# An encoder layer in three passes: gates as seven block products, scores on half-height tiles

**Profile.** How to read it: one execution, slowest core, us unless ns; L and a number is a source line. 1 busy time by engine, 2 the same in 40 slices (tenths; PEclk the granted TensorE clock), 3 DMA queues, 4 the chain that set the end, 5 groups by cost and what they waited for, 6 DMA issues and landing times.

```text
span 4371.1 us, 75157 instructions; the slowest of 8 cores (4348.0 to 4371.1 us)
## 1 busy us (share of the span) xinstructions
PE 4257.7 (97%) x23488; PEld 2056.3 (47%) x23488; DVE 2705.7 (62%) x3992; ACT 1817.8 (42%) x3048; POOL 1508.6 (35%) x2155
## 2 busy tenths in 40 slices
PE   6899999999999999999999999999999999999998
PEld 3454454555455455555544444444444444444444
DVE  5455555555555555555555777676767677776767
ACT  5344444444444444444433342424242423334242
POOL 2013343333343333333323332424242423324242
PEclk9999999999999999999999999999999999999999
DMA  9978878888777778788756565656656566656564
GB/s 224 191 221 242 239 250 250 251 251 252 244 248 242 241 246 247 245 242 246 235 203 219 185 223 179 227 180 226 214 186 214 188 222 193 212 187 223 178 227 150
DMA packets 495729, 966.08 MB, mean 221 GB/s; under 512 B 262384, under 2 KB 355696, under 8 KB 459504
## 3 DMA queue, kind: packets, MB, share of 16 engines
q1 hardware_dynamic: 428880, 759.91, 55.8%
q0 software_dynamic: 66464, 201.35, 14.9%
HBM read 786.68 MB, written 149.82 MB: 214 GB/s over the span
## 4 chain that ended last, share of the span: by engine, by line
PE 80%; issue 5%; DMA 5%; DVE 3%; POOL 2%; ACT 2%; SPq 1%; another core or an unknown queue 0%; ACTq 0%; DVEq 0%; POOLq 0%
PE ps L1041 60%; PE ps L1154 15%; PE ps L1168 3%; DMA sb_wst<-w_fi 3%; PE ps L1183 2%; DVE sb_xw L1419 1%; ACT sb_xnf L1219 1%; POOL sb_wot L991 1%; DMA sb_wst<-w_fd 1%; POOL sb_st L976 1%; POOL sb_mx L982 1%; ACT sb_pexp L1302 1%; DVE sb_xnf L1346 0%; DMA sb_mx<-x 0%; SPq L936 0%
## 5 line engine op out<-in xcount | busy, mean ns | idle before, releaser
L1041 PE MATMUL ps<-sb_xnT,sb_ring 128*128 128x512 bf16 (+2 forms) x5952 | 1334.3, 375 | 21.6 <-ACT sb_qT L1248 9.0
L1041 PE MATMUL ps<-sb_fx,sb_ring 128*128 128x512 bf16 x6160 | 1336.8, 380 | 18.5 <-ACT sb_m4c L1276 11.8
L1041 PEld LDWEIGHTS ps<-sb_fx,sb_ring 128*128 128x128 bf16 x6160 | 602.0, 98 | 751.8 <-issue 30.9
L1041 PEld LDWEIGHTS ps<-sb_xnT,sb_ring 128*128 128x128 bf16 x5952 | 569.1, 98 | 650.9 <-issue 45.8
L1508 DVE TENSOR_TENSOR sb_pexp<-sb_pexp,sb_er 128x1024 bf16<-128x1024 bf16 x340 | 251.2, 739 | 539.0 <-ACT sb_pexp L1295 348.8
L991 POOL TENSOR_TENSOR sb_wot<-sb_wst 128x128 bf16<-128x128 f32 x660 | 328.0, 522 | 556.1 <-DMA sb_wst<-w_fi 378.0
L1002 POOL TENSOR_TENSOR sb_m4c<-sb_m4c,sb_m5c 128x512 f32<-128x512 f32 x220 | 279.0, 1268 | 611.0 <-ACT sb_m5c L1278 610.6
L1154 PE MATMUL ps<-sb_ring,sb_hT 128*128 128x512 bf16 x2200 | 478.1, 379 | 0.0
L972 POOL TENSOR_SCALAR sb_st<-sb_st 128x1 f32<-128x1 f32 x244 | 46.4, 190 | 1109.6 <-ACT sb_junk L1219 598.1
L1436 DVE TENSOR_TENSOR ps<-ps,sb_m4c 128x512 f32<-128x512 f32 x220 | 153.8, 699 | 410.2 <-POOL sb_m1c L1005 340.6
L1259 ACT ACTIVATE sb_tmp<-ps,sb_bg 128x512 f32<-128x512 f32 x320 | 219.6, 687 | 348.2 <-PE ps L1041 347.9
(11 more groups left out here) (115 smaller groups left out, 5138.8 us busy)
## 6 DMA issues: line engine op xcount, KB each, us to landing
sb_ring<-s_win SPq DMA_DIRECT2D x195, 1024.0 KB, 8.9
sb_ring<-s_w SPq DMA_DIRECT2D x220, 896.0 KB, 5.5
sb_ring<-s_wd SPq DMA_DIRECT2D x70, 768.0 KB, 5.5
sb_ring<-s_wd SPq DMA_DIRECT2D x70, 640.0 KB, 4.2
sb_ring<-s_wbr SPq DMA_DIRECT2D x40, 1024.0 KB, 10.3
sb_ring<-s_wout SPq DMA_DIRECT2D x40, 1024.0 KB, 7.1
s_x<-sb_xw POOLq DMA_DIRECT2D x80, 512.0 KB, 7.1
sb_xr<-s_x POOLq DMA_DIRECT2D x80, 512.0 KB, 4.2
```

The lines of the kernel that those rows point to most:

```text
L1041: ins = handle.matmul(out_ap, l, m, start=(start and k == 0), stop=(stop and k == n - 1), skip_group_check=not (start and stop))
```

**Timings so far.**

| | us |
|---|---|
| median of 3 runs | 4370.44 (4368.36 to 4370.94) |
| profiled execution | 4372.64 |
| its span on the slowest core | 4371.1 |
| spans of the 8 cores | 4348.0 to 4371.1 |
| TensorE busy | 4257.7 (97%) |
| VectorE busy | 2705.7 (62%) |
| ScalarE busy | 1817.8 (42%) |
| GpSimd busy | 1508.6 (35%) |

**Task.**

```
xn = rms_norm(x)                                    # (L, 1024)
q, k, v, u, bg, cg, gl = split(xn @ w_in)           # 6 x 512 columns, gl: 2 x 1024
a = neighbourhood_attention(q, k, v, rpb)           # 8 heads x 64, 8 rows x 16 columns of a 64-wide grid
c = bg * conv3_depthwise(cg * u)                    # 512 channels
g_a, g_c = split(sigmoid(gl + b_gate))
x = x + (g_a * (a @ w_attn_branch) + g_c * (c @ w_conv_branch)) @ w_out
h = rms_norm(x) @ w_ffn_in                          # 2 x 2816 columns
x = x + (silu(h_gate) * h_up) @ w_ffn_down
y = rms_norm(x)
```

**Change tried.**

- Pass one: only q, k, v, u, Bg, Cg, attention and convolution. Their six weight groups stay in the ring (now six slots). The normed and transposed input, the attention output and the convolution output go to DRAM.
- Pass two, on 1024 tokens: the gate projection as seven block products of 512 tokens x 512 features x 128 columns, with tanh on the four combined results; branches; output projection. Its inputs come back from DRAM, the attention output through transposing DMAs.
- Pass three: the feed-forward as before.
- The scores: before, q was stored twice with the other head's half zeroed, and one 128-row matmul made two heads (256 columns). Now each head has a matmul of 64 rows and 128 columns, the two heads of a pair on the two halves of the array and in different PSUM banks.
- Weight sums are made in 41 pieces of 128x2048 inputs (132 of 128x512 before), laid out by the host. The early tiles are 10 instead of 14.

```
-PREP_FROM, PREP_TURNS = 140, 8
-N_PREP = 4 * NF + 4 * NK
+RESIDENT = (1, 2, 3, 5, 0, 4)
+PREP_FROM, PREP_TURNS = 62, 10
+N_PREP = 8 + NF + NK
...
+            elif b < NB:
+                units = self.bg_units(b) + self.q_units(b + 1) + self.z_units(b + 2)
+                if b < NB - 1:
+                    units += self.k_units(b + 2) + self.v_units(b + 2)
+                extras = self.pre_extras(b + 3) + [(0.2, lambda: self.put("cspill", b))]
...
+            self.weave(units, self.attn_chunks(b), extras=extras, behind=2)
...
+        self.mix_loads(0)
...
+        for s in range(NB // 2):
+            self.mix_pass(s)
+        for h in range(2):
+            for i in range(4):
+                self.put("fxload", 0, h, i)
+        for k in range(5):
+            self.put("fxsum", 0, k)
...
+    def mix_pass(self, s):
...
+        gate(0)
+        self.tick()
+        for c in range(1, 8):
+            gate(c)
+            self.tick()
+            branches(c - 1)
+            self.tick()
+        branches(7)
+        if s + 1 < self.NB // 2:
+            self.mix_loads(s + 1)
...
-                    wg = weights(wu)[:, :].rearrange("p (k u j w) -> p k j u w", k=8, j=2, u=2)
-                    xt = normed(b)
-                    pe.wait_ge(*vacant(t))
-                    group(bank_at(t), [(wg[:, kc, c % 2, u, :], xt[:, kc, :]) for kc in range(8)]).then_inc(filled(t), 1)
+            def seven(w4, parts, ts):
+                for m in (4, 5, 1, 2, 3, 7, 6):
+                    t = ts[m]
+                    pe.wait_ge(*vacant(t))
+                    group(bank_at(t), [(w4[:, kc, m - 1, :], parts[:, A_PART[m - 1], kc, :]) for kc in range(4)],
+                          start=m not in (2, 3, 7), stop=True).then_inc(filled(t), 1)
...
                     for hc in range(4):
-                        oap = bank(SB0 + hc // 2).rearrange("p (a g q) -> p a g q", a=2, g=2)[:, hc % 2, :, 128 - nq:128]
-                        ins = handle.matmul(oap, kT[kb % 3][:, hc, ki * 128:(ki + 1) * 128], qT[:, hc, :, q0:q0 + nq],
-                                            start=(hc % 2 == 0), stop=True, skip_group_check=True)
+                        for hh in range(2):
+                            half_rows = slice(64 * hh, 64 * hh + 64)
+                            oap = bank(SB0 + hh)[:, hc * 128 + 128 - nq:hc * 128 + 128]
+                            ins = handle.matmul(oap, kT[kb % 3][half_rows, hc, ki * 128:(ki + 1) * 128],
+                                                qT[b % 2][half_rows, hc, q0:q0 + nq],
+                                                start=(hc == 0), stop=True, skip_group_check=True)
...
+                elif name == "gate7":
...
+                    handle.tensor_tensor(out=bank_at(ts[7]), in0=bank_at(ts[7]), in1=m4c[p], op=ALU.add).then_inc(first_gate, 1)
...
+                    handle.tensor_tensor(out=m1c[p], in0=bank_at(ts[3]), in1=m1c[p], op=ALU.add).then_inc(emptied(ts[3]), 1)
...
+                    handle.tensor_tensor(out=m1c[p], in0=m1c[p], in1=bank_at(ts[2]), op=ALU.subtract).then_inc(emptied(ts[2]), 1)
...
+                    handle.tensor_tensor(out=bank_at(ts[6]), in0=bank_at(ts[6]), in1=m1c[p], op=ALU.add).then_inc(up_step, 2)
```

More of the change, by code:

```diff
@@ L110, in __init__ @@
         self.waiting = []
-        self.wseq = self.weights_in_order()
-        self.first_use = [g for g in dict.fromkeys(self.wseq) if g[0] not in ("w7", "wd7")]
-        self.prep_at = 0
+        self.wseq = [("win", g) for g in RESIDENT]
+        for s in range(NB // 2):
+            self.wseq += self.w_mix()
+        for s in range(NB // 2):
+            self.wseq += self.w_ffn()
+        self.casts = [("win", g) for g in RESIDENT] + [("wbr", 0), ("wbr", 1), ("wout", 0), ("wout", 1)]
         self.groups = 0
-        self.use = self.cast = 0
-        self.loaded = NSLOT
+        self.use = self.loaded = NSLOT
+        self.cast = 0
         self.group_done = {}
@@ L171, in wnext @@
         assert self.wseq[u] == expect, (self.wseq[u], expect)
[L172 to L180, removed]
+        self.load_upto(u - keep + NSLOT)
         self.use += 1
@@ L192, in turn, with unit @@
         return self.turns - 1
[L194 removed]
+    def unit(self, g, name, *more):
+        wu = RESIDENT.index(g)
         t = self.turn()
         n = self.turns
[L197 removed]
+        self.cast_upto(NSLOT + max(0, (n - 100) // 50))
         self.at[name] = t
@@ L212, in prepare @@
                 self.put("prep", "load", u)
[L213 to L216, removed]
+        elif 5 <= k <= 9 and u < N_PREP:
+            self.put("prep", "sum", u, k - 5)
+            if k in (6, 8):
                 self.put("prep", "cast", u, k)
@@ L268, in scale @@
         self.norm_scaled[v] = n
-        if kind == "m" or (kind == "e" and (b, i) == EARLY[0]):
-            self.xin_free = n
+        if kind == "m" or (kind == "e" and (b, i) in EARLY[:2]):
+            self.xin_done.append(n)
         self.put("scale", kind, b, i, v)
@@ L346, in z_units, with k_units, v_units @@
[L346 to L352, removed]
+    def k_units(self, b):
+        t0, t1 = self.span_of(b)[0]
+        return [(8 * (t1 - t0) / 512, lambda hc=hc: self.unit(1, ("k", b, hc))) for hc in range(4)]
+    def v_units(self, b):
+        t0, t1 = self.span_of(b)[0]
+        return [(8, lambda i=i: self.unit(2, ("v", b, i))) for i in range(t0 // 128, t1 // 128)]
@@ L353, in u_unit, with q_units, bg_units, z_units @@
+    def q_units(self, b):
+        return [(8, lambda hc=hc: self.unit(0, ("q", b, hc))) for hc in range(4)]
+    def bg_units(self, b):
+        return [(8, lambda c=c: self.unit(4, ("bg", b, c))) for c in range(4)]
+    def z_units(self, b):
+        w = 8 * (self.span_of(b)[1][1] - self.span_of(b)[1][0]) / 512
+        def u_unit(c):
             n = self.ucopies
             self.ucopies += 1
[L355 to L376, removed]
@@ L393, in attn_chunks, with c_unit @@
[L393 to L400, removed]
+            self.unit(3, ("u", b, c), n)
+        def c_unit(c):
+            n = self.ucopies - 1
+            self.at["ucopy", n] = self.unit(5, ("cg", b, c), n)
+        return [x for c in range(4) for x in ((w, lambda c=c: u_unit(c)), (w, lambda c=c: c_unit(c)))]
@@ new lines, in conv_part, with conv_extras, pre_tiles, pre_extras @@
+    def conv_part(self, b, c, k):
+        self.at["conv", b, c, k] = (self.bump("conv"), self.bump("conv"))[1]
+        self.put("conv", b, c, k, self.at["conv", b, c, k])
+    def conv_extras(self, b, start, step):
+        return [(start + step * (c + 1) + 0.3 * step * k, lambda c=c, k=k: self.conv_part(b, c, k))
+                for c in range(4) for k in range(3)]
+    def pre_tiles(self, b):
+        return () if b >= self.NBT else (0, 1) if b == self.NBT - 1 else (0, 1, 2, 3)
+    def pre_extras(self, b):
+        out = []
+        for i in self.pre_tiles(b):
+            out.append((0.005 + 0.2 * i, lambda i=i: self.pre_load(b, i)))
+            out.append((0.2 + 0.2 * i, lambda i=i: self.norm_tile("m", b, i)))
+            out.append((0.35 + 0.2 * i, lambda i=i: self.put("xt", b, i)))
+        return out
@@ L401, in attn_chunks @@
+    def attn_chunks(self, b):
+        sides = []
+        for i in range(4):
+            olist = [(o, *self.masks[b, i, o]) for o in slots_of(i) if self.masks[b, i, o][0].any()]
             for m, (o, some, every) in enumerate(olist):
                 sides.append(self.attn_side(b, i, o, some, every, m == 0, m == len(olist) - 1))
-                if m == behind - 1 and i > 0:
-                    sides.append((lambda i=i: self.turn_a(b, i - 1), None))
-        return sides + ([none] * behind + [(lambda: self.turn_a(b, 3), None)] if 3 in tiles else [])
@@ L462, in wout_units, with products @@
-    def wout_units(self, b):
-        ws, units = {}, []
-        def unit(i, n):
-            if i == 0 and n == 0:
-                ws[0] = self.wnext(("wout", 0))
-                ws[1] = self.wnext(("wout", 1), keep=1)
-            self.unit(ws[n], ("wo", b, i, n))
-            if n == 1:
+    def products(self, first_bank):
+        t = {m: self.turn(first_bank + q) for m, q in BANKS7}
+        n = self.groups
+        self.groups += 1
+        self.at["group", n] = t
+        return n, t
@@ new lines, in mix_loads, with gate, branches, out @@
+    def mix_loads(self, s):
+        for h in range(2):
+            self.put("xgload", s, h)
+        for k in range(5):
+            self.put("xgsum", s, k)
+        for h in range(2):
+            for i in range(4):
+                self.put("aload", s, h, i)
+            self.put("cload", s, h)
+    def mix_pass(self, s):
+        wu, keep = {}, {2: 1, 3: 2, 4: 3, 6: 1, 7: 2}
+        def gate(c):
+            w = self.wnext(("g7", c), keep.get(c, 0))
+            n, t = self.products(0)
+            self.at["gate", s, c] = n
+            self.group_done[w] = ("bank", t[6])
+            self.put("gate7", s, c, n, t, w)
+        def branches(c):
+            if c % 4 == 0:
```

(143 more changed lines are left out.)

672 lines of the change are left out of this document (294 added, 378 removed).

**Forecast.** The prediction took TensorE, 97% busy at full clock, to bound the kernel: 4370 - 69 - 60 - 10 + 15 + 15 + 35 = 4296 us, with 4240 to 4360 eight times in ten and chance of faster 0.84.

**After the run.** The edit cost 7.5% of the run time.

The changed kernel takes 4697.85 us, median of 4 runs, against 4369.40 before: ratio 1.0745 (95% interval 1.0724 to 1.0766). The profiled execution took 4700.04 us, its span on the slowest core is 4698.5 us, 327.4 us more than before.

What follows compares the result with a forecast made beforehand.

Steps and rivals of the forecast that it cites:

- the 2006 us given for it: Feed-forward: predicted to keep its 2006 us, unchanged by the change.
- stall a little in each of ten passes over 1024 tokens: +15: Pass two: gate chain and output stage, with VectorE nearly full, stall a little in each of ten passes; +15 us.
- The gates: Gate projection on TensorE: 2240 matmuls of 512 columns instead of 2560, at 217 ns each; -69 us.
- The scores on half-height tiles, -60 us: Pass one scores: paired half-size matmuls side by side halve streaming, -80 us; weight loads may hold some back, so -60 taken.
- Pass one, +35 us for denser attention: Pass one: a score chunk every 2.7 us instead of 3.7, VectorE from 55% to about 75%; +35 us.
- The strongest way to slower: Scores: single PSUM buffer freed late by ScalarE (+80 us) and pairs running one after another (+60): 4436 us; slower had chance 0.11.
- The starts of the passes, +15 us for loads and sums: Between the passes: TensorE waits for loads and five sums of 1.23 us, with a clock that dips; +15 us.
- The start, -10 us for fewer weights to cast: Kernel start: six weight groups to cast instead of 14 and no stores of them; -10 of some 50 us idle.

**Why the prediction was wrong.**

The prediction said 4296 us and faster; the kernel took 4698, slower by 7.5%. The feed-forward kept its time as predicted (2024 us against 2023; the 2006 us given for it is its 9240 matmuls at 217 ns, without the gaps, and is no term of the sum), so all of the miss lies in the 2675 us ahead of it, where 2274 were forecast.

**The main cause, pass two: the step that failed is "stall a little in each of ten passes over 1024 tokens: +15", said of the gate chain and the output stage; it cost 214 us.** What cost them are waits for DMA stores to land, which stand in the in-order queues of ScalarE and GpSimd ahead of the work that frees TensorE's PSUM banks. Pass two's 4800 matmuls of 217 ns are 1042 us; it took 1256, so the stalls and the clock behind them cost 214. The gate chain itself hardly stalled: a group of seven products takes 6.04 us of TensorE, 28 matmuls at 216 ns, and 14 us of waits in it all come right behind a restart. What stalled was the boundary between one 1024 tokens and the next: TensorE stood still 161 us in nine places. Around one of them the granted clock was 0.50 to 0.60 while it had nothing to do and 0.70 in the 10 us in which it began again, against 1.00 before. I had looked only at how busy VectorE is there, and had not followed the in-order queues. The square that begins the norm of a tile of 128 tokens writes into the buffer of the tile three before, so on ScalarE it waits until that tile has been stored. The kernel before has the same three buffers and stores as slow (median 8.5 us), and its ScalarE waited for none, since it makes four such tiles at a time and then pauses. The changed kernel makes eight in a row, which TensorE could feed every 3.46 us, and at the boundary looked at two stores took 7.9 and 14.1 us. The copies that free the PSUM banks for the next gate group come behind the last square.

Four kernels show the cause. With eight buffers instead of three for these tiles alone it took 4677.1 us (21 us less), since GpSimd then waited for another store, the one that must land before it reloads x into the same rows (19.9 us of such waits became 84.7). With VectorE's scale of the tile, its last step, two steps later alone it took 4729.3 us (31 more); with both 4579.6; with the reload also six steps later 4541.4. These three edits move no work and no bytes, and took 164 us out of pass two (1273.8 to 1109.5 us to the feed-forward), about half of the 327 us by which the changed kernel is slower. Full DMA engines alone are not the cause: in the last of these kernels they are as full at a boundary and the stores take longer (median 14.5 us), but ScalarE waits 30 us for them in all instead of 171, and GpSimd's reloads wait for none.

**The gates: right.** The 69 us less for seven products instead of eight are 28 matmuls where 32 stood, at the same 216 ns, 80 times.

**The scores on half-height tiles, -60 us: nothing came.** The sum took 60 us off, of the 80 that it gave for pairs that run side by side. Eight half-height matmuls take 0.33 us where four full ones took 0.44, but the eight value matmuls ahead of them go from 0.26 to 0.35 us, so the two together go from 0.70 to 0.68 us, some 7 us for the 340 full chunks, and the 70 halved ones are slower (0.58 us against 0.48), 7 us back. I had priced the scores without their neighbour. This is read from the two traces, and no run put the old scores back, so it is not shown by an experiment. The Trainium skill, "TensorE: Matmul & The Clock Gate", section "Part 3: Packing small matmuls — row/col tiling", gives 3.07 times for four tiles of 32 rows and 512 columns; the trace shows 1.3 times for two tiles of 128 columns, and even that is paid for.

**Pass one, +35 us for denser attention: too small by about 90.** That is what the other misses leave of the 402 us. Between 300 and 1300 us TensorE is busy 906 us at a clock of 0.97; before it was 987 us at 1.00 between 1000 and 2000 us. The direction was right, VectorE at 70% of the time (about 75% was forecast) and late for TensorE, but I had missed that GpSimd's larger sums, 128x512 where 128x128 stood, slow VectorE: with these sums of weights left out the kernel took 4626.9 us, 63 us less in pass one, and the product of 1024 columns fell from 891 to 693 ns on average. What is left is 67 us without work in TensorE between 300 and 1250 us, 34 of them waits for VectorE to empty the attention output. They may come from the single pair of output banks at a chunk every 2.4 us; that was not tried and stays open. One wait of 9.8 us at the end of pass one is an in-order queue again: VectorE works off four steps of the convolution ahead of the product that TensorE needs. The strongest way to slower that I had named, the single score buffer that ScalarE frees late, is not it: TensorE waited some 18 us for it in the whole kernel, 15 before.

**The starts of the passes, +15 us for loads and sums: 44 us too small.** TensorE stood still 47.6 us ahead of pass two and 18.2 ahead of the feed-forward, where 6.7 stood before. The two loads of the normed input landed 34.5 us after issue, behind 9.8 MB of weights and x issued just ahead of them. With these loads first, on top of the three edits above, the gap was 18.3 us, and the kernel 18 us shorter.

**The start, -10 us for fewer weights to cast: nothing.** TensorE waited 24 us for the first normed tiles, as before (26), and 16 us for weights (under 1 before).

The five misses, 199 + 44 + 60 + about 90 + 10, make up the 402 us; the 90 is the remainder and no check on the sum. With the edits to the queues and the loads the kernel takes 4523 us, still 3.2 to 3.5% over the kernel before: pass one keeps its loss.

**What to carry to other kernels.**

When a kernel is cut into passes, draw each engine's in-order queue across a pass boundary and ask at every wait for a store to land what stands behind it; busy shares and the steady state show nothing of it. Take such waits away together, since each alone only uncovers the next (one alone gained 21 us, another alone lost 31, both gained 119 and all three 157), and put reloads where their store has long landed. Price a reshaped matmul with its neighbours, from start to start, and large GpSimd operations by what they do to VectorE.

**What the runs showed of the hardware.**

- GpSimd's 128x512 sums of fp32 into bf16, in bursts of five (7.33 us), stretch VectorE operations with two tiles in SBUF as input: 128x1 from 0.21 to 1.22 us, 128x1024 bf16 from 0.69 to 1.75 us. The burst costs VectorE several us, while VectorE's busy share only rises from 63% (sums left out) to 70%.
- Eight value matmuls of 65 columns hold TensorE 0.26 us ahead of full-height scores and 0.35 us ahead of half-height ones. Between two value chunks of the changed kernel it is 0.26 us again (1295.18 to 1295.44 us).
- Between two stretches of 1024 tokens the granted clock is 0.50 while TensorE idles (1780 to 1790 us); in pass one, with gaps of up to 5 us every few tiles, a group of eight matmuls of 512 columns took 3.4 us in places where 1.73 is usual, and the mean from 300 to 1300 us was 0.97.
- With all three edits to pass two in, a store of 256 KB took 14.5 us to land in the median and 23.5 at most, against 6.9 and 14.1 in the changed kernel, and pass two was 164 us shorter: the time of a store counted only where a queue waited for it.
